# Tile order, weight loading and routing steps between the output projection and the experts of a decoder layer with a mixture of experts

**Profile.** How to read it: one execution, slowest core, us unless ns; L and a number is a source line. 1 busy time by engine, 2 the same in 40 slices (tenths; PEclk the granted TensorE clock), 3 DMA queues, 4 the chain that set the end, 5 groups by cost and what they waited for, 6 DMA issues and landing times.

```text
span 1768.1 us, 21657 instructions
## 1 busy us (share of the span) xinstructions
PE 1591.5 (90%) x8140; PEld 1282.7 (73%) x8140; DVE 734.4 (42%) x873; ACT 394.6 (22%) x482; POOL 340.8 (19%) x213
## 2 busy tenths in 40 slices
PE   4799999999999999989999998995799999999920
PEld 2459999999999999779999986875444444444400
DVE  3531035775443888563232334655011111111147
ACT  3462111212111111213222122331111111111133
POOL 2202212222221322112222221000111111001044
PEclk9699999999999999999999999995899999999955
DMA  9551112231112222113232335223899999999753
GB/s 406 220 197 69 48 54 60 59 90 49 47 47 60 70 79 78 30 30 89 59 89 60 89 93 175 108 85 132 342 361 365 366 374 366 369 370 365 282 215 120
DMA packets 54086, 290.40 MB, mean 164 GB/s; under 512 B 6792, under 2 KB 6792, under 8 KB 38928
## 3 DMA queue, kind: packets, MB, share of 16 engines
q1 hardware_dynamic: 40592, 241.06, 38.6%
q0 software_dynamic: 7984, 28.91, 4.2%
q10 hardware_dynamic: 5472, 19.93, 2.8%
HBM read 239.80 MB, written 50.79 MB: 164 GB/s over the span
## 4 chain that ended last, share of the span: by engine, by line
PE 80%; DVE 6%; issue 6%; POOL 3%; ACT 3%; DMA 3%; POOLq 0%; ACTq 0%; DVEq 0%; SPq 0%
PE ps L630 44%; PE ps L808 15%; PE ps L819 8%; PE ps L719 5%; POOL w_lo L1119 2%; PE ps L793 2%; DVE we L1605 1%; PE ps L751 1%; DMA raw<-w_out 1%; ACT S L929 1%; ACT w_hi L874 1%; PE ps L741 1%; PE ps L683 1%; PE ps L615 1%; DMA G<-xT 1%
## 5 line engine op out<-in xcount | busy, mean ns | idle before, releaser
L1119 POOL TENSOR_TENSOR w_lo<-raw,w_hi 128x1024 fp32r<-128x1024 f32 x92 | 223.3, 2428 | 750.0 <-ACT w_hi L874 687.0
L630 PE MATMUL ps<-h_hi,w_hi 128*128 128x344 f32 x1440 | 308.0, 322 | 15.5 <-POOL w_lo L1119 9.7
L630 PE MATMUL ps<-h_lo,w_hi 128*128 128x344 f32 x1440 | 306.3, 321 | 0.0
L630 PE MATMUL ps<-h_hi,w_lo 128*128 128x344 f32 x1440 | 304.7, 320 | 0.0
L808 PE MATMUL ps<-we,xgT 128*128 128x512 f32 x608 | 269.2, 596 | 0.0
L630 PEld LDWEIGHTS ps<-h_hi,w_hi 128*128 128x128 f32 x1440 | 241.3, 188 | 22.3 <-issue 22.2
L630 PEld LDWEIGHTS ps<-h_lo,w_hi 128*128 128x128 f32 x1440 | 244.0, 189 | 0.0
L630 PEld LDWEIGHTS ps<-h_hi,w_lo 128*128 128x128 f32 x1440 | 240.7, 188 | 0.0
L808 PEld LDWEIGHTS ps<-we,xgT 128*128 128x128 f32 x608 | 113.4, 192 | 128.4 <-issue 128.4
L1293 DVE SCALAR_TENSOR_TENSOR G<-G,sm 128x1024 f32<-128x1024 f32 x120 | 183.9, 1532 | 20.8 <-DVE G L1293 18.8
L874 ACT ACTIVATE w_hi<-raw 128x1024 fp32r<-128x1024 f32 x92 | 97.0, 1055 | 212.2 <-PE ps L630 208.2
(11 more groups left out here) (241 smaller groups left out, 1672.8 us busy)
## 6 DMA issues: line engine op xcount, KB each, us to landing
we<-w_exp SPq DMA_DIRECT2D x38, 2048.0 KB, 12.9
we<-w_exp SPq DMA_DIRECT2D x38, 1024.0 KB, 7.4
raw<-w_gate SPq DMA_DIRECT2D x32, 768.0 KB, 5.2
y_scratch<-yb ACTq DMA_DIRECT2D x38, 512.0 KB, 12.5
y_scratch<-zeros SPq DMA_DIRECT2D x64, 256.0 KB, 5.3
raw<-w_mix SPq DMA_DIRECT2D x14, 1024.0 KB, 4.9
h_f_area<-w_mod SPq DMA_DIRECT2D x8, 1024.0 KB, 21.9
m<-w_mod SPq DMA_DIRECT2D x8, 1024.0 KB, 6.8
```

What stands on the lines that cost most here:

```text
L630: mmi = pe.matmul(ps[:, 3 * s + a, 0:TT], w[:, s, k, :], rr[:, k, a, :], start=(k == 0 and x == 0), stop=(k == nk - 1 and x == 2))
L1119: pool.tensor_tensor(w_lo[:, s, :, :].rearrange("p k n -> p (k n)"), raw[:, s, :], w_hi[:, s, :, :].rearrange("p k n -> p (k n)").bitcast( ...
```

**Starting point.**

| what | value |
|---|---|
| median of three runs | 1766.01 us |
| runs | 1765.88, 1766.01, 1769.23 us |
| span of the profiled execution | 1768.1 us |
| busy share of the span: TensorE, VectorE, ScalarE, GpSimd | 90%, 42%, 22%, 19% |
| share of the chain that ended last: TensorE | 80% |
| mean granted clock of TensorE | 0.948 |

**Reference program.**

```python
x  = x + g1 * (m @ w_out)
h2 = rmsnorm(x, norm2_g) * (1 + sc2) + sh2
g_logits = h2 @ w_rg + b_rg                  # 4 groups
e_logits = h2 @ w_re + b_re                  # 32 experts, 8 per group
# top group, in it the top 2 experts, softmax weights
# (token, choice) pairs sorted by expert; each expert's list padded to blocks of 128
y_block = (silu(xb @ w_eg[e]) * (xb @ w_eu[e])) @ w_ed[e]
x = x + g2 * (sum over the 2 choices of weight * y)
y = rmsnorm(x, final_g)
```

**Modification.**

- Order of tiles: the 8 sample rows become position 0 (`ORDER`), the prompt tiles follow, through projection, routing and final combination.
- w_out: slices 0 and 1 still come into `raw`; slices 2 to 4 and 5 to 7 come as two loads of 1.5 MB straight into the memory where their low parts will lie (`wo_f32` is the place of `wo_lo`), issued when the last group that reads that memory is done (`grp` at N_GROUPS - 1). SP's loads of the modulation rows and of the routing constants follow.
- `project` takes slices and a bank: positions 0 and 1 share the slices as they come; later positions are cut up, with turns, logits and ranks between the parts.
- Ranks: `before[p]` holds the running sum of the earlier positions' MS (one more addition in `route`), so that each tile needs two matmuls. `places` takes over, per tile, the rank of each token in its expert, its quotient by 128 and the one-hot rows `in_place`, now times the token number; for the last three tiles it comes after the totals.
- After the totals VectorE makes only the blocks (`based`, `first`, `block`) and one `in_block`.
- Expert loads: block 1 waits until the first gather has landed, blocks 2 and 3 until the second has.
- ScalarE's order: three normalisations are interleaved at the start, then normalise(p), exponentials(p-1), h2_columns(p).
- One semaphore replaces two for the last rows (`fg_g2_in`).

```diff
+        wo_raw = [raw[:, 0, :], raw[:, 1, :]] + [wo_f32[:, k, :] for k in range(2, KD)]
+        ORDER = [TILES - 1] + list(range(TILES - 1))
@@ SP
-            for k in range(3):
-                load_wo(k)
+            for k in range(2):
+                sp.dma_start(wo_raw[k], A["w_out"][:, k, :]).then_inc(wo_in[k], 16)
+            sp.wait_ge(grp, N_GROUPS - 1)
+            for k in (2, 5):
+                sp.dma_start(wo_f32[:, k:k + 3, :], A["w_out"][:, k:k + 3, :]).then_inc(wo_in[2 + k // 5], 16)
             sp.wait_ge(grp, N_GROUPS)
...
             for b in range(WB):
-                if b == 2:
-                    sp.wait_ge(gathers, 2)
+                if b == 1:
+                    sp.wait_ge(xg_in[0], 16)
+                elif b == 2:
+                    sp.wait_ge(xg_in[1], 16)
                     sp.wait_ge(blocks_done, 2)
                 load_experts(b, b, False)
@@ TensorE
+            def ranks(p):
+                t = ORDER[p]
+                pe.wait_ge(mask_done, p + 1)
+                pe.matmul(ps[:, 7, t * NE:(t + 1) * NE], r("tri"), MS[:, t, :], start=True, stop=False)
+                return pe.matmul(ps[:, 7, t * NE:(t + 1) * NE], ones, before[:, p, :], start=False, stop=True)
+            for k in range(KD):
+                pe.wait_ge(wo_lo_done[k % 2], k // 2 + 1)
+                pe.wait_ge(m_lo_done, k + 1)
+                project(0, (k,), 6)
+                project(1, (k,), 0)
+            for p in range(2, TILES):
...
+                else:
+                    project(p, range(0, 3), bank)
+                    ranks_alone(p - 3)
+                    project(p, range(3, 6), bank)
+                    turn_h2(p - 1)
+                    project(p, range(6, KD), bank)
+                    logits(p - 1)
@@ VectorE
+            def places(t0, nt, inc):
...
+                one = tt(scr, M12[:, :, at, :], rank.unsqueeze(1).to_broadcast([P, 2, nt, NE]), MUL)
...
+                link(dve.tensor_reduce(rsel[:, :, at], scr, AXX, ADD))
+                link(tt(over, rsel[:, :, at].unsqueeze(3).to_broadcast([P, 2, nt, 9]),
+                        r("thr").unsqueeze(1).unsqueeze(1).to_broadcast([P, 2, nt, 9]), ALU.is_ge))
+                link(dve.tensor_reduce(qsel[:, :, at], over, AXX, ADD))
+                link(stt(place, rsel[:, :, at], 1.0 / P, qsel[:, :, at], MUL, SUB))
+                for ch in range(2):
+                    for t in range(t0, t0 + nt):
+                        link(ts(in_place(ch * TILES + t), r("places"), place[:, ch, t - t0:t - t0 + 1], r("tokens")[:, t:t + 1],
+                                ALU.is_equal, MUL))
...
+            residual(0, 6)
+            modulated(0)
+            residual(1, 0)
+            modulated(1)
+            residual(2, 2)
+            modulated(2)
+            route(0)
+            route(1)
+            for p in range(3, TILES):
+                residual(p, 2 * ((p + 1) % 2))
+                dve.wait_ge(rank_tile, p - 2)
+                places(ORDER[p - 3], 1, p - 2)
+                modulated(p)
+                route(p - 1)
+            route(TILES - 1)
+            dve.wait_ge(rank_tile, TILES)
...
+            places(ORDER[TILES - 3], 3, 0)
             dve.wait_ge(expert_prod, 1)
             cp(block_e[:, 0:BLOCKS], ps[:, 5, 0:BLOCKS]).then_inc(blocks_done, 1)
+            link(tt(based, M12, base.unsqueeze(1).unsqueeze(1).to_broadcast([P, 2, TILES, NE]), MUL))
+            link(dve.tensor_reduce(first, cmp_[:, 0:2 * TILES * NE].rearrange("p (j e) -> p j e", e=NE), AXX, ADD))
+            link(tt(block, first, ranked[:, 2 * TILES:4 * TILES], ADD))
+            tt(in_block[:, :, :], block.unsqueeze(2).to_broadcast(hot), r("after").unsqueeze(1).to_broadcast(hot),
+               ALU.is_equal).then_inc(hot_done, 1)
```

More of the change, by code:

```diff
@@ L319, in build @@
         m_hi_done, m_lo_done = sem("m_hi_done"), sem("m_lo_done")
-        wo_in = [sem("wo_in%d" % j) for j in range(3)]
+        wo_in = [sem("wo_in%d" % j) for j in range(4)]
         wo_hi_done = sem("wo_hi_done")
@@ L498, in _ @@
             load_x(0)
[L499 to L502, removed]
             load_x(1)
[L504 to L507, removed]
+            for j, vec in enumerate(vectors):
+                load_rows(sp, rows[:, j, :], None, vec, rows_in)
+            sp.wait_ge(m_ready, KD)
             for j, vec in enumerate(vectors):
                 load_rows(sp, None, rows_s[0:NS, j, :], vec, rows_s_in)
[L510 to L520, removed]
+            sp.dma_start(r3[:, :], A["routing"]).then_inc(r3_in, 16)
+            for p in range(TILES):
+                at, n = pos_rows(p)
+                sp.wait_ge(x1_done, p + 1)
+                sp.dma_start(x1d[at:at + n, :], xt[0:n, p % 2, :]).then_inc(x1_out[p % 2], 16)
+                sp.wait_ge(h2_done, p + 1)
+                sp.dma_start(h2d[at:at + n, :], h2[0:n, p % 2, :]).then_inc(h2_out[p % 2], 16)
+                if p + 2 < TILES:
+                    sp.wait_ge(x1_out[p % 2], 16 * (p // 2 + 1))
+                    load_x(p + 2)
             sp.wait_ge(blocks_done, 1)
-            sp.wait_ge(rank_prod, 1)
+            sp.wait_ge(rank_tile, TILES)
             sp.wait_ge(x1_out[0], 16 * 5)
@@ L745, in _ @@
             MS = MK[:, 2, :].rearrange("p (t e) -> p t e", t=TILES)
-            def ranks(t):
-                pe.wait_ge(mask_done, min(t + 1, TILES))
-                for u in range(min(t + 1, TILES)):
-                    mmi = pe.matmul(ps[:, 7, t * NE:(t + 1) * NE], r("tri") if u == t else ones, MS[:, u, :],
-                                    start=(u == 0), stop=(u == min(t, TILES - 1)))
-                return mmi
-            for t in range(TILES + 2):
-                if t < TILES:
-                    project(t)
-                if t > 1:
-                    logits(t - 2)
-                if 0 < t <= TILES:
-                    turn_h2(t - 1)
-                if t > 2:
-                    ranks(t - 3)
@@ L767, in _ @@
+            turn_h2(TILES - 1)
+            logits(TILES - 1)
+            pe.wait_ge(rank_read, TILES - 3)
+            for p in range(TILES - 3, TILES):
+                ranks(p)
+            pe.matmul(ps[:, 7, TILES * NE:(TILES + 1) * NE], ones, before[:, TILES, :], start=True, stop=True
+                      ).then_inc(rank_tile, 3)
             pe.wait_ge(expert_in, 1)
@@ L1470, in residual @@
                 tt(h2[0:n, s, :], h2[0:n, s, :], R[0:n, 2, :], ADD).then_inc(h2_done, 1)
-            def route(t):
-                n = tile_rows(t)[1]
+            def places(t0, nt, inc):
+                at = slice(t0, t0 + nt)
+                scr, over = (rt[:, 64:128], rt[:, 0:18]) if nt == 1 else (turn[:, 0:2 * nt * NE], turn[:, 256:256 + 18 * nt])
+                scr = scr.rearrange("p (c t e) -> p c t e", c=2, t=nt)
+                over = over.rearrange("p (c t j) -> p c t j", c=2, t=nt)
+                place = rt[:, 18:18 + 2 * nt].rearrange("p (c t) -> p c t", c=2)
+                rank = ps[:, 7, t0 * NE:(t0 + nt) * NE].rearrange("p (t e) -> p t e", t=nt)
+                one = tt(scr, M12[:, :, at, :], rank.unsqueeze(1).to_broadcast([P, 2, nt, NE]), MUL)
+                if inc:
+                    one.then_inc(rank_read, 1)
+                    dve.wait_ge(rank_read, inc)
+                else:
+                    link(one)
+                link(dve.tensor_reduce(rsel[:, :, at], scr, AXX, ADD))
[7 more added lines that the diff above has]
+                                ALU.is_equal, MUL))
@@ L1531, in _ @@
-            link(tt(M12, M12, rank.unsqueeze(1).to_broadcast([P, 2, TILES, NE]), MUL))
-            slot, place, block = (rt[:, at:at + 2 * TILES] for at in (128, 0, 32))
-            link(dve.tensor_reduce(slot, MK[:, 0:2, :].rearrange("p c (t e) -> p (c t) e", t=TILES), AXX, ADD))
-            hot = [P, 2 * TILES, BLOCKS]
-            link(tt(in_block[:, :, :], slot.unsqueeze(2).to_broadcast(hot), r("blocks").unsqueeze(1).to_broadcast(hot),
-                    ALU.is_ge))
-            link(dve.tensor_reduce(block, in_block[:, :, :].bitcast(F32), AXX, ADD))
```

254 lines of the change are left out of this document (135 added, 119 removed).

**After the run.** Change in run time: -1.1%.

The median is 1746.53 us (four runs, 1745.59 to 1747.54) against 1765.95 us (four runs, 1763.68 to 1769.23) of the kernel before on the same chip: a ratio of 0.9889, 95% interval 0.9875 to 0.9903, or 19.4 us. The forecast was 14.3 us, 1751.7. The time lies in the range, but at rival 1 (1746.9), which had a chance of 0.26, and not at the case that I called likeliest.

A forecast was written before the change was run, and what follows sets the result against it. TensorE was taken to bound the expert stage (busy 430.94 of 431.00 us), but not the 200 us ahead. Terms −0.4 − 7.6 − 3.1 − 5.4 + 1.5 + 0.7 = −14.3 from 1766.0 gave 1751.7 us, range 1744.5 to 1758.

The forecast's parts named there:

- rival 1: At w_out, VectorE gets its turn between two GpSimd subtractions, everything after 4.8 us earlier: 1746.9 us; chance 0.26.
- w_out: First tiles: VectorE's slice 1 ends at 1068.7 after three GpSimd subtractions; positions 0 and 1 end at 1088.0 and 1089.4.
- Tile loop: Projections after the first tiles: 14.23 us a position, last projection ends at 1189.9 against 1190.3, −0.4 us.
- The stall: In the tile loop, TensorE's `logits(1)` waits for `route(0)`: 0 to 2.4 us, taken as 1.5.
- Last tile to totals: From the last projection to the totals of the ranks: 20.7 us instead of 28.3, −7.6 us.
- Totals to table: From the totals to the table's matmuls: 8.7 us instead of 11.8, −3.1 us.
- Table to experts: Before the first `gate_up`: second gather lands in 5.6 us instead of 11.01, −5.4 us; third gather late, +1.5.
- the third gather: Wanted when `gate_up(0)` ends: 10 us of cover against 11.01 for a gather among loads, +1.5 us, bounds 0 and 6.
- End: After the experts: the last store has 128 rows instead of 8, +0.7 us, between 0 and 2.6.
- Rival 2: Before the experts, the second gather lands as late as before because load 1 overtakes it: 1757.1 us; chance 0.12.
- rival 3: At the experts, the third gather waits behind all held-back loads, 17 us stall instead of 1.5: 1769 us; chance 0.04.
- rival 4: From last tile to totals, the tail isn't shortened because a full tile now stands there: 1759.3 us; chance 0.08.

The follow-up runs named there:

- e8: The kernel before the change, unchanged, run again for a second profile: 1765.7 us.
- e7: Changed kernel with low parts of w_out slices 0, 1, 2, 4, 6 on GpSimd and 3, 5, 7 on VectorE: 1745.00 us.
- e2: Changed kernel with one-hot rows and places of all nine tiles made after the totals, none in the tile loop: 1751.03 us.
- e1: Changed kernel with expert loads issued as in the kernel before, none waiting for a gather's landing: 1753.82 us.
- e3: Changed kernel with the 8 sample rows as the last position again, the full tiles first: 1741.79 us.
- e5: Changed kernel with ranks and totals as full sums again, one matmul for each tile ahead instead of the running sum: 1754.84 us.
- e10: Changed kernel with low parts of w_out slices 0 and 1 on GpSimd alone first, slices 2 to 7 on VectorE: 1740.94 us.
- e4: Changed kernel with w_out coming slice by slice through three buffers, as in the kernel before: 1747.37 us.

**Why the prediction came out as it did.**

**w_out: the step that failed.** "I take the upper, since those rows have the same kind of instruction": of two rows that disagreed I took the one that looked alike, 1068.7, and it was 1063.4. e8 shows that the row I built on was one execution's, and it was not quite alike either: there VectorE's instruction had begun first, at w_out GpSimd's. The earlier trace rows shows 3.36 us for VectorE's subtraction beside one of GpSimd's of 2.62, but GpSimd had no second one waiting there, so it couldn't tell who comes next. After does: one for one (3.38 for slice 1, then 7.88 for three). The rule of the Trainium skill that I set against those rows ("SBUF — State Buffer", section "SBUF: two separate sides": the pair is locked by whoever starts first, for a whole instruction) gives, read as first come, first served, about the 3.1 to 3.4 us of after, e7 and e8: VectorE waits for one instruction and not for three. The trace agrees with it there; the one 8.62 us contradicts it, since VectorE had begun first. The two positions ended 5.0 us earlier than forecast, at 1083.0 and 1084.4; 0.6 us of this lie ahead of w_out (1054.73 against 1055.33). (Two of the forecast's figures don't add up: the slices end at 1089.6 and not 1089.4, and rival 1 is 4.7 us and not 4.8. Neither matters here.)

**Tile loop.** The period was forecast at 14.23 us; the chain gives 14.25 (1159.59 to 1173.84). The places cost nothing in it (e2). The stall was forecast at 1.5 us and is 0.96, but behind it the clock fell, which cost 1.5 (below): position 3 ended 31.65 us after position 0, where the forecast had 30.7 and e1, without the fall, has 30.1. The next five positions took 71.8 us instead of 71.2, since position 4 took 14.7. So of 5.0 us earlier 3.5 were left at the last projection: 1186.4 against 1189.9.

**Last tile to totals.** 20.7 forecast, 20.68 measured; by e3 and e5 it holds terms of opposite sign: the short sums are worth 8.6 us (29.30 against 20.68), and a full tile at the end costs 3.35 (20.68 against 17.33). Of the 7.8 us gained that leaves 2.5 to the new order of logits and routing and whatever else changed there; no run undid that alone.

**Totals to table.** 8.7 forecast, 8.85 measured.

**Table to experts.** The second gather's 5.4 us came, and the stretch shrank by 5.25 to 5.54. The mechanism was right; e1 shows that against the wrong alternative it was too small, since without the held-back loads the first gather would have been late too. Of the 1.5 us for the third gather 0.1 came (0.7 and 0.9 in e7 and e10, where the code is the same): it took 10.36 us instead of 11.01, and `gate_up(0)` covered 8.39 of it from its start 1.9 us after the issue.

**End.** Forecast +0.7, and 1.0 us the other way (69.43 against 70.41). In all profiles with the sample rows first this stretch is 68.75 to 69.43, with them last 70.27 to 70.82. I had priced the longer last store and not what goes ahead of it; what that is I did not test. The store itself cost nothing: behind GpSimd's last product 5.0 us are left in the span before and after.

**The sum.** Against the forecast the last projection is 3.5 us better, the third gather 1.4, the end 1.7: 6.6, where forecast and median differ by 5.1. The 1.5 us left over are no more than two executions differ by in the same code (experts of before: 441.40 and 438.62). Rival 1 was right in mechanism. That its number fits so closely is partly luck: a third gather and an end that are 3.1 us better than it had them stand against the clock's 1.5 and those 1.5. Rival 2 is refuted by the second gather's 5.6 us, rival 3 by the third's 10.36, rival 4 by the 20.68.

**What to carry to other kernels.**

Before a wait is built out of one long row, look whether the same instruction, in another execution, shows it again. Where two engines take turns on a resource, moving work between them moves the wait (e7); setting their work apart in time removes it (e10). A transfer that is on the path should be compared with what will be moving when it starts after the change, not before it: earlier tables ran into the loads that were held back here.

**What the runs showed of the hardware.**

**Two-operand instructions on GpSimd and VectorE.** Alone, 1024 elements take 2.40 us on GpSimd and 1.15 on VectorE; in turn, GpSimd's take 3.3 to 3.4 and VectorE's 3.1 to 3.4, nearly the sum. 8.62 us for one of VectorE's appeared once, in one of two profiles of the same program and in none of the eleven others.

**The clock after a short wait.** In after, TensorE waited 0.96 us, ran sixteen short matmuls, and then dropped to half (windows of after, then of e1, where the same wait of 0.96 us stands at the same place):

```profile
1104.60:1106.80 2.20, 2.20 (x18) 2.16 (x19) 1.86 (x15) 0.52 (x3) 0.00 (x0) 1.00 0.80 251
1107.40:1110.90 3.50, 3.50 (x11) 2.65 (x10) 2.99 (x21) 0.39 (x2) 0.00 (x0) 0.53 0.26 98
```

```profile
1105.05:1107.30 2.25, 2.25 (x18) 2.20 (x19) 1.91 (x15) 0.55 (x3) 0.00 (x0) 1.00 0.84 251
1107.40:1110.90 3.50, 3.50 (x21) 2.98 (x20) 3.01 (x18) 0.39 (x2) 0.00 (x0) 1.00 0.34 136
```

Granted 0.53, near the level of 1.2 GHz, against 1.00. The fall came in the profiles of after, e4, e7 and e10 and not in those of e1, e2 and e5, with the same wait in each; it makes 1.5 us (131.65 against 130.18). What decides it the runs don't show.

**The last expert block** is another such place: the stretch from the first `gate_up` to the last expert matmul is 438.1 to 438.6 us in e2, e7 and e8 and 439.7 to 441.5 in the others. From the third block to the last but one each takes 11.39 us in every profile, as forecast (11.4); the last, from its `gate_up` on, takes 17.98 us in e2 and 20.70 in after. In the last 25.6 us of the stretch the clock was 0.87 in after, with 54 matmuls, and 1.00 in e2, with 60:

```profile
1645.70:1671.30 25.60, 22.00 (x54) 9.89 (x52) 4.05 (x6) 1.79 (x3) 0.00 (x0) 0.87 0.14 58
```

```profile
1645.00:1670.60 25.60, 22.00 (x60) 9.98 (x58) 4.06 (x6) 1.79 (x3) 0.00 (x0) 1.00 0.24 99
```
